# Two weight tensors laid out in HBM load by load instead of partition by partition

**Trace summary.** The page is one execution under the profiler, slowest core; times in us unless marked ns, Lnnn a source line. Parts: engine busy times, 40 slices in busy tenths (PEclk is TensorE's granted clock), DMA queues, the critical chain, the costliest instruction groups (busy, mean ns, idle before and its releaser), DMA issues.

```text
span 916.4 us, 11597 instructions; the slowest of 8 cores (913.0 to 916.4 us)
## 1 busy us (share of the span) xinstructions
PE 762.5 (83%) x4605; PEld 624.1 (68%) x4605; DVE 535.5 (58%) x1123; ACT 264.9 (29%) x435; POOL 0.2 (0%) x4
## 2 busy tenths in 40 slices
PE   4089998799899879998799897999899955677765
PEld 2089998699899869998588675887699511222331
DVE  0946555423589976543799888989679732410000
ACT  1120010000201034210787767877511130030100
POOL 0000000000000000000000000000000000000000
PEclk9579999999999989999999999999999988989999
DMA  9999999999999999999999999999999999999997
GB/s 269 334 338 336 330 329 336 339 339 331 331 343 333 327 334 339 333 331 328 337 340 334 330 338 340 327 336 339 338 326 338 338 343 328 335 328 342 338 332 244
DMA packets 42251, 303.11 MB, mean 331 GB/s; under 512 B 4691, under 2 KB 5076, under 8 KB 5590
## 3 DMA queue, kind: packets, MB, share of 16 engines
q1 hardware_dynamic: 41760, 301.22, 97.5%
q10 hardware_dynamic: 438, 1.16, 0.4%
HBM read 302.10 MB, written 0.26 MB: 330 GB/s over the span
## 4 chain that ended last, share of the span: by engine, by line
DMA 49%; PE 30%; DVE 15%; ACT 3%; issue 2%; SPq 0%; ACTq 0%; DVEq 0%
DMA ring<-stream_in 45%; PE bank L608 16%; DVE ada_buf L1370 5%; PE bank L716 4%; PE bank L718 4%; PE bank L717 4%; DVE ring_lo L1415 3%; DMA small<-small_in 2%; DVE conv_out L1603 2%; DVE odd_taps L1603 2%; DMA ada_buf<-ada_in 1%; ACT w_hi L1088 1%; SPq L571 0%; PE bank L688 0%; PE bank L747 0%
## 5 line engine op out<-in xcount | busy, mean ns | idle before, releaser
L608 PE MATMUL bank<-h,ring 128*128 128x128 f32 (+3 forms) x2176 | 307.7, 302 | 40.0 <-ACT h L1106 29.0
L608 PEld LDWEIGHTS bank<-h,ring 128*128 128x128 f32 x2176 | 300.6, 196 | 48.5 <-ACT h L1106 26.5
L1370 DVE SCALAR_TENSOR_TENSOR ada_buf<-ada_buf,cond 128x1024 f32<-128x1024 f32 x144 | 170.9, 1219 | 21.0 <-DMA ada_buf<-ada_in 21.0
L1415 DVE TENSOR_TENSOR ring_lo<-ring,w_hi 128x1024 fp32r<-128x1024 f32 x132 | 155.1, 1221 | 18.7 <-ACT w_hi L1088 18.0
L1088 ACT ACTIVATE w_hi<-ring 128x1024 fp32r<-128x1024 f32 x132 | 135.8, 1062 | 55.3 <-DMA ring<-stream_in 28.8
L626 PE MATMUL bank<-ring,h 128*64 128x512 f32 (+2 forms) x384 | 76.8, 536 | 40.9 <-DMA ring<-stream_in 38.4
L716 PE MATMUL bank<-w_hi,h_hi 128*128 128x512 f32 x192 | 74.5, 388 | 13.0 <-DVE h_lo L1404 7.0
L626 PEld LDWEIGHTS bank<-ring,h 128*64 128x64 f32 x384 | 25.9, 142 | 87.0 <-DMA ring<-stream_in 53.5
L718 PE MATMUL bank<-ring_lo,h_hi 128*128 128x512 f32 x192 | 73.4, 382 | 0.0
L717 PE MATMUL bank<-w_hi,h_lo 128*128 128x512 f32 x192 | 73.1, 381 | 0.0
L608 PE MATMUL bank<-first_act,ring 128*128 128x192 f32 x352 | 59.7, 333 | 3.5 <-DMA ring<-stream_in 3.4
(11 more groups left out here) (204 smaller groups left out, 670.8 us busy)
## 6 DMA issues: line engine op xcount, KB each, us to landing
ring<-stream_in SPq DMA_DIRECT2D x214, 1024.0 KB, 30.2
ada_buf<-ada_in SPq DMA_DIRECT2D x72, 1024.0 KB, 29.4
ring<-stream_in SPq DMA_DIRECT2D x2, 512.0 KB, 8.2
x<-x_in ACTq DMA_DIRECT2D x1, 768.0 KB, 13.2
small<-small_in ACTq DMA_DIRECT2D x1, 290.5 KB, 19.8
out_x<-end_x SPq DMA_DIRECT2D x2, 128.0 KB, 1.7
mats<-ident_in ACTq DMA_DIRECT2D x1, 64.0 KB, 16.1
cond<-c_in ACTq DMA_DIRECT2D x1, 4.0 KB
```

The costliest lines, as they stand in the source:

```text
L608: mm = nc.tensor.matmul(out, ring[slot_at(b)][:, i, :], rhs, start=start, stop=stop)
L1370: V.scalar_tensor_tensor(w, w, 1.0, cond[:], ALU.mult, ALU.mult, accum_out=mods[:, i:i + 1]).then_inc(mod_cols.sem, 1)
L1415: V.tensor_tensor(ring_lo[slot_at(b)][:, i:i + HALF_BLOCK, :], ring[slot_at(b)][:, i:i + HALF_BLOCK, :], w_hi[g % HI_BUFS][:].bitcast(F32) ...
```

**Timings so far.**

- time, median of 3 runs: 909.44 us (909.38 to 909.61)
- the profiled execution: 918.55 us; span 916.4 us
- spans of the 8 cores: 913.0 to 916.4 us
- TensorE busy: 762.5 us (83%)
- VectorE busy: 535.5 us (58%)
- ScalarE busy: 264.9 us (29%)
- moved by the DMA engines: 303.11 MB, mean 331 GB/s
- a load, issue to landing (median): 30.2 us weights, 29.4 us ada

**Reference program.**

```python
cond = jax.nn.silu(c)
for l in range(DEPTH):
    mod = (cond @ ada_w[l] + ada_b[l]).reshape(b, N_MOD, 1, D_MODEL)   # ada_w[l]: 1024 x 9216
    ...
    h = modulate(rmsnorm(x, ffn1_norm[l]), sh1, sc1)
    x = x + 0.5 * g1 * swiglu(h, ffn1_wi[l], ffn1_wo[l])
    h = modulate(rmsnorm(x, mix_norm[l]), sh2, sc2)
    x = x + g2 * hybrid_mixer(h, ...)       # attention, pooling, conv, short conv; gates; w_o
    h = modulate(rmsnorm(x, ffn2_norm[l]), sh3, sc3)
    x = x + 0.5 * g3 * swiglu(h, ffn2_wi[l], ffn2_wo[l])
```

**Patch.** The host puts the index of the load outermost in both tensors, so that the 128 rows of 8 KB of one load follow one another in HBM; the loads index the first axis instead of the second. The bytes, their places in SBUF, the order of the loads and all waits are the same.

```diff
                 if kind == "ada":
-                    sp.dma_start(ada_buf[slot][:], io["ada"][:, i]).then_inc(slot_loaded[slot].sem, 16)
+                    sp.dma_start(ada_buf[slot][:], io["ada"][i]).then_inc(slot_loaded[slot].sem, 16)
                 elif i == BLOCKS - 1:
                     sp.dma_start(ring[slot][:, 0:BLOCK - DK, :],
-                                 io["stream"][:, i][:, 0:BLOCK - DK, :]).then_inc(slot_loaded[slot].sem, 16)
-                    sp.dma_start(ring[slot][:, BLOCK - DK:, :], io["stream"][:, i][:, BLOCK - DK:, :]).then_inc(
+                                 io["stream"][i][:, 0:BLOCK - DK, :]).then_inc(slot_loaded[slot].sem, 16)
+                    sp.dma_start(ring[slot][:, BLOCK - DK:, :], io["stream"][i][:, BLOCK - DK:, :]).then_inc(
                         end_loaded.sem, 16)
                 else:
-                    sp.dma_start(ring[slot][:], io["stream"][:, i]).then_inc(slot_loaded[slot].sem, 16)
+                    sp.dma_start(ring[slot][:], io["stream"][i]).then_inc(slot_loaded[slot].sem, 16)
...
-        "stream": np.stack(stream).reshape(BLOCKS, BLOCK, P, P).transpose(2, 0, 1, 3),
-        "ada": f["ada_w"].transpose(0, 2, 1).reshape(-1, ADA_BLOCK, P, D).transpose(2, 0, 1, 3),
+        "stream": np.stack(stream).reshape(BLOCKS, BLOCK, P, P).transpose(0, 2, 1, 3),
+        "ada": f["ada_w"].transpose(0, 2, 1).reshape(-1, ADA_BLOCK, P, D).transpose(0, 2, 1, 3),
```

**Estimate beforehand.** The transfers were taken to bound the kernel from first load to last, 288 MiB at 335 GB/s taking 901 us. From 909.4 us, 0.3% for adjacent rows (2.7 us) gave 906.7 us, range 894 to 912 us.

**Outcome.** Run time went down by 0.52%.

The changed kernel took 905.43 us (905.01 to 906.5, 4 runs) against 909.53 us of the kernel before (909.38 to 911.44, 4 runs): ratio 0.9948, 95% interval 0.9934 to 0.9963. It is faster by half a per cent, 4.1 us between the medians.

The account below looks back on a forecast made before the run.

Parts of the forecast that it names:

- the 0.3%: Gain in rate put on adjacent rows of a load, an estimate and no reading: 2.7 us, 909.4 to 906.7 us.
- The transfers bound the kernel: First load to last: weights' queue occupies 97.5% of the engines' time; each per cent of rate is worth about 9 us.
- Nothing but the distance changes: All loads: same 1 MB loads, 8 KB rows, waits and order; only the HBM distance between a load's rows changes.
- The stretches with rows 576 KB and 1.72 MB apart run at one rate: 20 to 100 us at 336 GB/s, 450 to 600 us at 335: a threefold distance, no difference in rate.
- Adjacent rows may save a little of what the memory spends between pieces: Rows of a load in HBM: adjacency put at 0.3% of rate, 2.7 us; faster by over 0.2% given 0.45.
- The way to slower: Engines reading within one megabyte meet: 1.5% of rate, plus 13.5 us, about 923 us; slower by over 0.2% given 0.20.

**Why the prediction was right, and where its reason failed.**

The forecast was 906.7 us, in a range of 894 to 912 us, with faster the likeliest; the kernel took 905.43 us against 909.53 us, ratio 0.9948 (0.9934 to 0.9963). The main cause of the gain: with the 128 rows of a load in a region of 1 to 5 MB, the packets of the queue that brings both tensors leave less of the 16 DMA engines' time free. The clearest pair of profiles, of one set of comparisons, is the kernel before and a kernel whose rows of a weight load lie 40 KB apart within 5 MB: their share of that time rose from 98.6 to 99.2% (mean of the eight cores, 30 to 630 us), with the mean packet at 345 ns in both. The changed kernel itself has 99.2 to 99.4% on its eight cores, the kernel before 98.4 to 98.9% in its two profiles. That queue fills the kernel from end to end (97.5% before and 97.8% after, over the whole span), so the time fell as the share rose. What in the memory makes the free time isn't shown.

That the number came out near is in part luck: the 0.3% rested on no row and was put on the adjacency of rows, which turned out to play no part. The lower end of the range, 894 us, wasn't worked out either.

- *The transfers bound the kernel, so a change of rate passes to the end nearly whole.* Right. Between the kernel before and one with the weights' rows 40 KB apart and the ada tensor laid out load by load, profiled in one set of comparisons, the queue's share rose by 0.6% and the timed ratio was 0.9938 (922.98 and 917.09 us). TensorE's busy time was 763.1 and 762.3 us in those two, and the change itself left it at 762.5 and 762.4 us.
- *Nothing but the distance changes: same packets, bytes, order.* Right: 41760 packets and 301.22 MB in the queue on both sides.
- *The stretches with rows 576 KB and 1.72 MB apart run at one rate (336 and 335 GB/s), which speaks for a limit that doesn't ask where the rows lie.* The reading is true, the inference wrong. With the ada tensor laid out load by load, the weights' rows 344 KB apart took 909.24 us against 909.98 us, ratio 0.9996 (0.9988 to 1.0005), and 40 KB apart the ratio was 0.9938 (0.9926 to 0.9950). Both distances in the trace lay on the same side of a change of rate that comes somewhere between 40 and 344 KB.
- *Adjacent rows may save a little of what the memory spends between pieces; 0.3%, 2.7 us.* This step failed, in its mechanism and somewhat in its size. The gain is there with no two rows of a weight load adjacent (40 KB apart, 0.9938), so adjacency isn't what pays; the term measured 4.1 us, 0.45 to 0.52%, in place of 2.7 us. It goes with the bytes: with the weights alone laid out load by load the ratio was 0.9954, with the ada tensor alone 0.9990.
- *The way to slower: all sixteen engines meet in one part of the memory.* It didn't happen: the layouts with the rows of a load within 1 MB and within 5 MB are the ones that gained, and their mean packet was no longer (with the rows of a weight load adjacent and with rows 40 KB apart 345 ns, with the kernel before 345 ns, in one set of comparisons).

The Trainium skill's page "DMA: Bandwidth & Descriptors", section "Latency and other measured facts", reports copies between HBM tensors that slow down with row distances at large powers of two (207 GB/s at 512 KiB, 103 at 4 MiB, 214 at 4 MiB with 4 KiB of padding) and advises padding or laying tiles out contiguously. The distances here, 576 KB and 1.72 MB, aren't powers of two and cost half a per cent, so its large losses are not what this change removed; the second half of its advice, contiguous tiles, agrees with the ratio of 0.9948, though rows 40 KB apart gained as much.

What stays open: whether the time between packets grows with the distance of neighbouring rows, with the number of far places that a load touches (128 at 344 KB and beyond) or with the width of the region, what in the memory makes it, and where between 40 and 344 KB it sets in. The two runs meant to part places from width, with sixteen pieces of 64 KB, were slow for another reason, below.

**What to carry to other kernels.**

Where one queue keeps the DMA engines occupied from end to end, lay each load's rows within a few megabytes: it costs the host a transposition and the kernel nothing, and gave 0.5 to 0.6% here (rows 8 KB apart and 40 KB apart); adjacency isn't needed. When the trace shows two settings at one rate, ask whether a third on the far side of both may differ before calling the limit blind to it. And subtract no spans of profiles taken in different sets of runs: read shares and mean packet times, or profile both kernels side by side.

**What the runs showed of the hardware that was not expected.**

The shape in which a transfer was written mattered far more here than the distance of its rows. With 1 MB loads whose source is 16 x 8 rows of 8 KB, in place of 128 rows, the kernel took 1308 to 1317 us in place of 910 us, in three layouts (pieces 13.8 MB apart, the same with 8 KB of padding, all within 1 MB), with the same 41760 packets. In the layout within 1 MB the mean packet was 501 ns, in place of 341 to 345 ns, and the rate over the whole kernel 232 GB/s. That the shape is the cause is argued from its being what the three share; it was not tested with all else the same. The Trainium skill's page "DMA: Bandwidth & Descriptors", section "The descriptor swizzle", says that in an ordinary 128-partition load each engine writes partitions of a single SBUF port. A deal of the rows over the engines that breaks this may be what lengthened the packets, but no run here shows which engine moved which row, so it remains a guess.

The same unchanged kernel ran at two levels: 909.5 to 910.0 us in three sets of comparisons and 923.0 us in a fourth, 1.4% apart, more than the whole effect studied. The profiles show this difference in the mean packet: 345 ns in the four profiles of the set at 923 us and 341 ns in the profile of the weights with rows 344 KB apart, from a set at 910 us, and in that of the changed kernel (905.01 us). The first profile of before was of an execution of 918.55 us and had 345 ns. The layout moved the queue's share and not the mean packet. What makes the levels isn't shown.
